# Reordered work behind two post-norms, and constant products on TensorE while it waits

**Trace summary.** One profiled execution on the slowest core, in us unless ns is written; L12 is line 12 of the kernel. 1 busy time (PEld: TensorE's weight loads), 2 busy tenths in 40 slices (PEclk: granted clock), 3 DMA queues, 4 the chain that ended last, 5 costly groups with the idle time before them and its releaser, 6 DMA issues.

```text
span 1457.6 us, 29627 instructions
## 1 busy us (share of the span) xinstructions
PE 1366.9 (94%) x12187; PEld 1308.1 (90%) x12187; DVE 1036.4 (71%) x1709; ACT 764.7 (52%) x1262; POOL 110.6 (8%) x127
## 2 busy tenths in 40 slices
PE   7998999998798999997999799999999989999998
PEld 6997988896798999997998599999999988999986
DVE  5769899895686666557598977787565565788754
ACT  5584384335644544345467765444454546644543
POOL 2000000000100211000010100111000100011100
PEclk9999999898899999999999899999999999999999
DMA  8633510120154553763584335553766621455462
GB/s 265 179 106 126 174 58 2 61 89 31 58 189 130 173 174 116 246 192 116 158 234 146 102 118 172 178 196 93 248 185 173 203 87 59 145 181 194 160 210 79
DMA packets 199151, 211.55 MB, mean 145 GB/s; under 512 B 8634, under 2 KB 190666, under 8 KB 198874
## 3 DMA queue, kind: packets, MB, share of 16 engines
q1 hardware_dynamic: 196938, 201.39, 43.5%
q0 software_dynamic: 2000, 8.46, 2.0%
q10 hardware_dynamic: 96, 0.02, 0.0%
HBM read 208.22 MB, written 1.64 MB: 144 GB/s over the span
## 4 chain that ended last, share of the span: by engine, by line
PE 73%; DVE 15%; issue 5%; ACT 3%; DMA 2%; POOL 1%; SPq 0%; DVEq 0%; ACTq 0%; POOLq 0%
PE pb L434 19%; PE pb L436 18%; PE pb L435 18%; DVE w_lo L475 2%; DVE pj L1537 2%; PE pb L2571 1%; PE pb L2570 1%; PE pb L2569 1%; PE pb L2110 1%; DVE sub L1465 1%; PE pb L2496 1%; PE pb L2153 1%; PE pb L2099 1%; DVE sub L1466 1%; PE pb L2105 1%
## 5 line engine op out<-in xcount | busy, mean ns | idle before, releaser
L434 PE MATMUL pb<-x_hi,w_hi 128*128 128x256 f32 x1984 | 567.6, 286 | 19.6 <-DVE w_lo L475 9.9
L475 DVE TENSOR_TENSOR w_lo<-raw,w_hi 128x1024 fp32r<-128x1024 f32 (+2 forms) x384 | 469.3, 1225 | 153.2 <-ACT w_hi L469 152.3
L469 ACT ACTIVATE w_hi<-raw 128x1024 fp32r<-128x1024 f32 (+2 forms) x384 | 395.6, 1040 | 328.3 <-PE pb L436 262.2
L435 PE MATMUL pb<-x_lo,w_hi 128*128 128x256 f32 x1984 | 563.9, 284 | 0.0
L436 PE MATMUL pb<-x_hi,w_lo 128*128 128x256 f32 x1984 | 563.6, 284 | 0.0
L434 PEld LDWEIGHTS pb<-x_hi,w_hi 128*128 128x128 f32 x1984 | 383.5, 193 | 23.9 <-DVE w_lo L475 15.3
L435 PEld LDWEIGHTS pb<-x_lo,w_hi 128*128 128x128 f32 x1984 | 383.6, 193 | 0.2
L436 PEld LDWEIGHTS pb<-x_hi,w_lo 128*128 128x128 f32 x1984 | 383.4, 193 | 0.0
L706 POOL TENSOR_TENSOR sub<-sub,rstd 128x256 f32<-128x256 f32 x66 | 72.3, 1110 | 581.3 <-ACT sub L1034 581.3
L434 PE MATMUL pb<-act_hi,w_hi 128*128 128x256 f32 x392 | 111.9, 285 | 4.0 <-DVE w_lo L475 4.0
L436 PE MATMUL pb<-act_hi,w_lo 128*128 128x256 f32 x392 | 111.5, 284 | 0.0
(11 more groups left out here) (334 smaller groups left out, 2200.7 us busy)
## 6 DMA issues: line engine op xcount, KB each, us to landing
raw<-in_ffn_w_up_dram SPq DMA_DIRECT2D x55, 1024.0 KB, 5.1
raw<-in_w_in_dram SPq DMA_DIRECT2D x28, 1024.0 KB, 5.2
raw<-in_ssd_w_in_dram SPq DMA_DIRECT2D x20, 1024.0 KB, 5.4
raw<-in_ffn_w_down_dram SPq DMA_DIRECT2D x16, 1024.0 KB, 5.1
raw<-in_fox_w_in_dram SPq DMA_DIRECT2D x16, 1024.0 KB, 5.7
raw<-in_ffn_w_down_dram SPq DMA_DIRECT2D x16, 896.0 KB, 5.1
raw<-in_ffn_w_gate_dram SPq DMA_DIRECT2D x11, 1024.0 KB, 5.3
raw<-in_ssd_w_out_dram SPq DMA_DIRECT2D x8, 1024.0 KB, 5.4
```

Of the source, the lines that this page charges most:

```text
L434: pe.matmul(o, w_hi[m][:, k, :], hi[:, k0 + k, :], start=first and k == 0, stop=False)
L435: pe.matmul(o, w_hi[m][:, k, :], lo[:, k0 + k, :], start=False, stop=False)
L469: act.activation(piece(ly, w_hi[m], nk, m), raw_piece(ly, s, nk, m), ACT.Copy).then_inc(sem("w_hi_ready"), 1)
L475: dve.tensor_tensor(piece(ly, w_lo[m], nk, m), raw_piece(ly, s, nk, m), piece(ly, w_hi[m], nk, m).bitcast(F32), ALU.subtract).then_inc(sem ...
```

**Starting point.**

| what | value |
|---|---|
| time, median of 3 runs | 1459.42 us (1458.62 to 1460.79) |
| the profiled execution: its own time | 1459.41 us |
| its span in the profile | 1457.6 us |
| mean granted TensorE clock | 0.966 |
| TensorE matmul busy | 1366.9 us (94%) |
| VectorE busy | 1036.4 us (71%) |
| ScalarE busy | 764.7 us (52%) |
| TensorE's share of the chain that ended last | 73% |
| first post-norm: last product of the layer before / first of the layer behind | 453.21 / 460.57 us |
| second post-norm: the same | 658.20 / 665.57 us |

**Task.**

```python
x = x + rms_norm(merged @ w_out[i], post_mix_norm[i])      # post-norm 0
h = rms_norm(x, pre_ffn_norm[i])
f = (jax.nn.silu(h @ ffn_w_gate[i]) * (h @ ffn_w_up[i])) @ ffn_w_down[i]
x = x + rms_norm(f, post_ffn_norm[i])                      # post-norm 1
# second block
hn = rmsnorm(h, mix_norm_g[i])
proj = hn @ w_in                                           # ssd_z is its first part
```

**Change tried.**

- The column sums take four TensorE products (the sum of tiles 0 to 4, and tiles 5, 6, 7) where they took three; VectorE makes four additions where it made five.
- Ten products of two constant matrices (128x128, float32) into PSUM bank 6, which nothing reads, follow the column sums.
- In the `spread` unit TensorE waits for the first tile's high half alone, makes its eight products with it, and then waits for the low half.
- VectorE's order in `post_norm` starts with scale and add of tile 0, then of tile 1, then the low half of tile 0.
- In `up0` and `ssd_z` the weights of unit 1 are split one block step sooner (the first of them at step 0, ahead of the second norm's root).
- The load of ScalarE's table for the root moves from the post-norm into the layer before it.

```diff
                     def products(m, k):
-                        pe.matmul(o, w_hi[m][:, k, :], hi[:, k, :], start=k == 0, stop=False)
+                        pe.matmul(o, w_hi[m][:, k, :], hi[:, k, :], start=False, stop=False)
...
-                    for k in range(nk - 2):
+                    pe.wait_ge(sem("x_hi_ready"), in_base + 1)
+                    for m in range(done):
+                        pe.matmul(pb[m][:, 0:T], w_hi[m][:, 0, :], hi[:, 0, :], start=True, stop=False)
+                        pe.matmul(pb[m][:, 0:T], w_lo[m][:, 0, :], hi[:, 0, :], start=False, stop=False)
+                    pe.wait_ge(sem(in_ready), in_base + 1)
+                    for m in range(done):
+                        pe.matmul(pb[m][:, 0:T], w_hi[m][:, 0, :], lo[:, 0, :], start=False, stop=False)
+                    for k in range(1, nk - 2):
...
-        BRANCH_ADDS, TREE_ADDS, TILE_ADDS = 5, 2, 6
+        BRANCH_ADDS, TREE_ADDS, TILE_ADDS = 4, 2, 6
...
         def split_next(split, eng, ly, nxt, u, p, m, last):
-            if ly.name in SPREAD and isinstance(u, int) and u + m == 0:
-                return
+            if ly.name in SPREAD and isinstance(u, int):
+                if u == 0:
+                    split(eng, ly, 1, 1, m)
+                if u == 0 or (u, m) == (1, 0):
+                    return
...
             def post_norm(i, n, nxt):                     # ScalarE
-                log_exp()
...
             def w_out_hook(u, m):
                 j = M_PER_UNIT * u + m
+                if j == 1:
+                    log_exp()
...
             def down0_hook(u, m):
                 first = L["down0"].evac0
+                if (u, m) == (L["down0"].k_split, 0):
+                    log_exp()
...
-                scale(0)                                  # VectorE
-                for k in range(1, KC + 3):
-                    if k < KC:
-                        scale(k)
-                    if k < KC + 1:
-                        add(k - 1)
-                    if k >= 3:
-                        low(n, k - 3)
+                for k in range(2):
+                    scale(k)
+                    add(k)
+                low(n, 0)
+                scale(2)
+                for k in range(2, KC):
+                    if k + 1 < KC:
+                        scale(k + 1)
+                    add(k)
+                    low(n, k - 1)
+                low(n, KC - 1)
...
-                pe.wait_ge(sem("osq_ready"), (KC - 1) * (i + 1))
-                mm(pb[7][:, 0:T], ones[:, :], sub[:, KC - 2, :], start=False, stop=False)
+                for k in (KC - 3, KC - 2):
+                    pe.wait_ge(sem("osq_ready"), (KC - 1) * i + k + 1)
+                    mm(pb[7][:, 0:T], ones[:, :], sub[:, k, :], start=False, stop=False)
...
+            def keep_busy(n):
+                for _ in range(n):
+                    mm(pb[6][:, 0:P], ones[:, :], ident[:, :], start=True, stop=True)
+
             post_squares(0)
+            keep_busy(10)
...
             post_squares(1)
+            keep_busy(10)
```

More of the change, by code:

```diff
@@ L1701, in w_out_hook @@
                 j = M_PER_UNIT * u + m
-                if j >= 3:
+                if 3 <= j < 3 + BRANCH_ADDS:
                     branch_add(0, j - 2)
@@ L1757, in down0_hook @@
                     branch_add(1, m)
-                if u == len(L["down0"]) - 1 and m >= 2:
-                    branch_add(1, M_PER_UNIT + m - 2)
+                if (u, m) == (len(L["down0"]) - 1, 2):
+                    branch_add(1, M_PER_UNIT)
             ffn(0, L["up0"], L["down0"], branch_out(1, 64), L["ssd_z"], down0_hook)
```

**Outcome.** The kernel now needs 1.0% less time.

| what | before | after |
|---|---|---|
| time, median of 4 runs each | 1460.11 us (1458.62 to 1460.94) | 1444.37 us (1443.60 to 1446.35) |
| ratio, 95% interval | | 0.9895 (0.9878 to 0.9913) |
| profiled execution: own time, span | 1459.41, 1457.6 us | 1446.35, 1444.6 us |
| mean granted TensorE clock | 0.966 | 0.975 |
| first post-norm: last product of the layer before to first product of unit 1 | 453.21 to 477.68: 24.47 us | 453.44 to 471.54: 18.10 us |

The kernel became 1.05% faster. The profiled executions differ by 13.0 us, 12.6 of them in the two stretches of the last two lines, each read from one trace; the medians differ by 15.7. In a later comparison six runs of the changed kernel gave 1445.56 us (1438.36 to 1450.59) and the kernel before 1458.06, a ratio of 0.9912 (0.9882 to 0.9942).

The account below looks back on a forecast made before the run. The prediction took one chain at each post-norm, which leaves TensorE idle, as the bound. Its terms sum to 6.3 us at each, 12.6 us for two; allowing some 0.5 us for handovers it gave 1447.5 us, range 1443.5 to 1453.5.

Parts of the forecast that it names:

- Column sums: At each post-norm: with one VectorE addition fewer, the last sum product starts near 454.65 instead of 455.77, saving 1.1 us.
- The early split of the second unit's weights: After the first unit: weights split one step sooner, ahead of the second root, remove most of a 1.8 us wait; 1.5 us.
- Early start on the high half and VectorE's order: At each post-norm: real products start about 1.5 us after the root on the first tile's high half; some 1.0 us.
- The limit that was named: In the first unit: the second tile's low half, about 3.8 us after the root, becomes the next limit.
- The clock: Behind each post-norm's idle stretch: full clock kept, about 29 products save 0.095 us each, 2.7 us.
- The step that failed: At each post-norm: ten constant products fill 2 to 3 us of idleness; the remaining pause under 1 us keeps full clock.
- That the layers behind keep TensorE fed: Behind the post-norms: TensorE stays supplied, so little of the 12.6 us saving is given back.
- 0.5 for handovers: Allowance for some 0.5 us of the saving lost in handovers.
- The feared way to the other side: At post-norms: constants at half clock take over 6 us, real products queue behind; about 1463 us; chance of slower 0.03.

**Why the prediction was right, and where it credited the wrong part.**

The main cause of the measured outcome: at each of the two post-norms the way from the last product of the layer before to the second unit of the layer behind fell from 24.4 to 18.1 us, together 12.6 us of the 13.0 us between the profiled executions. Real products are those of the layers, as against the column sums and the constants. The fall has four parts, each read from a trace or a run.

- **Column sums, predicted 1.1 us.** With four additions on VectorE instead of five and a fourth product on TensorE, the last sum starts 1.41 us after the layer's last product, where it was 2.56: 1.15 us. Right. Not run alone; but with the old sums and the late split put back together and the constants left out, the place that kept its clock took 20.91 us, 2.80 more than 18.11, and less the 1.66 of the split that leaves 1.14.
- **The early split of the second unit's weights, predicted 1.5 us.** With the old, late split put back alone, TensorE's 1.8 us wait was there again and the stretch grew from 18.1 to 19.8 us: 1.66 us. Right.
- **Early start on the high half and VectorE's order, predicted 1.0 us.** With VectorE's old order and TensorE's wait for both halves put back alone, the stretch grew by 2.34 us and the clock was at half for 3.4 us. Such 3.4 us cost 1.50 us in the kernel before with only the constants added, which has that same order (23.26 less 21.76 us at its two places), so about 0.85 is the earlier start, the rest clock. The limit that was named, the second tile's low half 3.8 us after the root, came at 3.81.
- **The clock, predicted 2.7 us.** The size was right: the 18.1 us are the 24.4 less 1.15, 1.66, 0.85 and a rest of about 2.7, and the kernel before stood at 1.2 GHz for 6.8 us at each place, the changed one never. With the constants alone added to the kernel before, the first place kept its clock and took 21.76 us where it had taken 24.47: 2.71 us.

The step that failed is the one that gave the 2.7 us to the ten constant products and to a remaining pause under 1 us. Without the constants the pause was 2.62 us, and the clock stayed at 1.00 at all four places in two traces, with the same 18.1 us. With the constants but the old order it fell at both, behind a pause of only 1.98 us. What the clock went with is the distance between real products: 7.4 us cost 6.8 us at half speed, 6.2 us cost 3.4 with or without constants, 5.8 us cost 3.4 or nothing, and 4.6 us cost nothing at any of ten places. Equal idle pauses of 4.21 us went with 6.8 us at 7.4 us and with 3.4 us at 6.2 us. One case does not fit: at 7.4 us with the constants it cost 3.4 us or nothing. So the distance is what the traces go with, not a cause that is shown. The change brought it from 7.4 to 4.6 us, 1.15 by shorter sums and 1.6 by the early start. So the shorter sums and the new order together earned the clock; in the finished kernel the traces show nothing that the constants add at the post-norms. They help in the old chain: alone on the kernel before they kept the clock at one place and halved the loss at the other, and the median went from 1459.5 to 1453.4 us, though the traced execution, 1459.20 us, gave the gain back elsewhere.

What they are worth in the whole is not settled. Ten runs with them had a median of 1445.2 us, ten without 1448.8. Two pairs of traces put 2.6 and 2.2 us of the difference behind the post-norms, in half-clock stretches at other waits, and 1.0 and 2.1 us ahead of the first of them, where no constant has run yet.

That the layers behind keep TensorE fed, so that little is given back, held in the sum only, and by luck. Between the two post-norms 2.0 us were lost: a weight load took 6.51 us instead of 5.76, TensorE waited 2.3 us for its split instead of 1.6, and the clock dropped there for 3.4 us. That loss came in all four traces of the changed kernel with and without the constants; the two traces of the changed kernel with the old order kept the clock there and took 180.3 and 180.7 us, as the kernel before did (180.5). The part behind the second post-norm was 2.6 us shorter, which no term foresaw and nothing here explains. The two cancel, so the saving stayed near the 12.6 us of the two places.

The forecast was 1447.5 us. Its own numbers (1459.4 less 12.6, and 0.5 for handovers) give 1447.3. Measured were 1444.4, and 1445.6 in a later comparison of six runs; the profiled execution took 1446.35, and the other three of its four runs, from which there is no trace, lie 1.4 to 2.8 us below it.

The feared way to the other side, constants at half speed delaying the real work, did not occur: the ten products took 2.39 us and ended 0.40 us before the first real one.

**What to carry to other kernels.**

- Where TensorE waits long enough to lose its clock, shorten the chain first. Here 2.7 us less between real products also brought back 2.7 us lost at half speed, in steps and not evenly: the first 1.15 us halved the stretch at 1.2 GHz, the next 1.6 us ended it.
- Before crediting filler products with a kept clock, run the kernel without them. The idle pause in front of the first product did not predict the clock (1.98 us lost it, 2.62 us mostly kept it); the distance between real products did so better.
- Follow a saving into the layers behind: here TensorE came to a weight load earlier, waited longer for it and lost its clock there, which cost 2.0 us.
- If a slow first unit hides no work for the next, split the next weights one block step sooner, ahead of the next root: 1.7 us at each place.

**What the runs showed of the hardware.**

- At the post-norms half-clock stretches came as about 3.4 or 6.8 us, and one kernel had both outcomes, clock kept and clock lost, at equal pauses: with the constants alone the clock held at 460 us and fell at 664.65 us, behind pauses of 1.98 us. The Trainium skill, page "TensorE: Matmul & The Clock Gate", Part 1, says that what the clock gate judges TensorE's activity by is free-running and does not restart with a kernel, so that the point of transition varies. The two places fit that; no run here varied it alone.
- Ten constant float32 products (20 passes, busy for 2.39 us at clock 1.00) changed nothing where real products lay 6.2 us apart, 3.4 us at half speed with them and without them, and helped where they lay 7.4 us apart: none or 3.4 us instead of 6.8. Whether their kind (float32, 128 columns), their number or the pause behind them limits this was not tried.
- Executions of one kernel on one chip spread over up to 12 us (1438.4 to 1450.6), and their mean clock went with it (0.980 and 0.966). One wait shows how a clock can go either way: over the traces of all these kernels, at TensorE's wait for split weights between the two post-norms the clock was kept behind 1.53, 1.55 and 1.94 us (the kernel before, and the changed kernel with the old order) and lost behind 1.82, 1.91, 1.94 and 2.0 to 2.4 us (all others).
